# RWKV-7 recurrence: both base inverses sent and fetched on SyncE's queue, none on GpSimd's

### Which function is being tuned?

```python
def rwkv7_scan(r, w, k, v, kk, a, reverse):
    ...
    def step(state, inp):
        r_t, w_t, k_t, v_t, kk_t, a_t = inp
        sa = jnp.einsum('bhvk,bhk->bhv', state, kk_t)
        state = (state * w_t[:, :, None, :]
                 - sa[..., None] * (kk_t * a_t)[:, :, None, :]
                 + v_t[..., None] * k_t[:, :, None, :])
        return state, jnp.einsum('bhvk,bhk->bhv', state, r_t)
    ...
y = (rwkv7_scan(r_h, decay_h[0], k_dir[0], v_h, kk, a_h[0], reverse=False)
     + rwkv7_scan(r_h, decay_h[1], k_dir[1], v_h, kk, a_h[1], reverse=True))
```

### What was edited?

Before, SyncE sent and fetched XT (a = 0) and GpSimd sent and fetched X (a = 1), each as soon as `base` was done, through one helper. Now SyncE does both: store X, store XT, then wait for X's store and fetch X (two transfers), then wait for XT's store and fetch XT. The semaphores, the buffers and the waits for them stay. GpSimd goes from one `base` to the next, and its wait for the zeroed scratch goes with the helper, since SyncE has the same wait.

```diff
-        def send_inverses(eng, n, a, dst):
-
-            if n:
-                eng.wait_ge(base_in[a], 32 * n)
-            eng.dma_start(diagonal("inverses", a), XB[:, a]).then_inc(base_out[a], 16)
-            eng.wait_ge(base_out[a], 16 * (n + 1))
-            if a == 0 and n >= 2:
-                eng.wait_ge(u_mm, 2 * (n - 1))
-            if a == 1 and n:
-                eng.wait_ge(inv_mm, FILLS * (n - 1) + 8)
-            for e in range(2):
-                eng.dma_start(dst[rows(e), :, :], square("inverses", a, e)).then_inc(base_in[a], 16)
-
...
             def inverses(n):
+
                 sp.wait_ge(base_done, n + 1)
-                send_inverses(sp, n, 0, XT[n % 2])
+                for a in (1, 0):
+                    if n:
+                        sp.wait_ge(base_in[a], 32 * n)
+                    sp.dma_start(diagonal("inverses", a), XB[:, a]).then_inc(base_out[a], 16)
+                for a, dst in ((1, X), (0, XT[n % 2])):
+                    sp.wait_ge(base_out[a], 16 * (n + 1))
+                    if a == 0 and n >= 2:
+                        sp.wait_ge(u_mm, 2 * (n - 1))
+                    if a == 1 and n:
+                        sp.wait_ge(inv_mm, FILLS * (n - 1) + 8)
+                    for e in range(2):
+                        sp.dma_start(dst[rows(e), :, :], square("inverses", a, e)).then_inc(base_in[a], 16)
...
             for n in range(UNITS):
                 base(n)
-                if n == 0:
-                    pool.wait_ge(zeroed, 64)
-                send_inverses(pool, n, 1, X)
             pool.wait_ge(v_in[0], V_SUM * TILES + 16)
```

### What did one profiled run look like?

How to read it: one execution, slowest core, us unless ns; L and a number is a source line. 1 busy time by engine, 2 the same in 40 slices (tenths; PEclk the granted TensorE clock), 3 DMA queues, 4 the chain that set the end, 5 groups by cost and what they waited for, 6 DMA issues and landing times.

```text
span 1646.3 us, 26004 instructions
## 1 busy us (share of the span) xinstructions
PE 1473.4 (89%) x11264; PEld 738.0 (45%) x11264; DVE 525.4 (32%) x725; ACT 237.0 (14%) x473; POOL 217.2 (13%) x381
## 2 busy tenths in 40 slices
PE   5999987988998699599998998998989989989987
PEld 2444444788887555433433334334334324324322
DVE  8755633566665355401011011011001101101104
ACT  1343311112221112110100100000000000000002
POOL 6122413433444130000000000000000000000000
PEclk7999989999999799599999999999999999999999
DMA  8144475666764671489999999999999999999994
GB/s 265 49 169 153 153 250 168 147 133 140 162 134 68 182 292 42 204 331 424 427 425 422 428 426 424 426 426 425 424 428 424 424 430 424 423 427 426 424 424 187
DMA packets 158437, 500.37 MB, mean 304 GB/s; under 512 B 97264, under 2 KB 106608, under 8 KB 125584
## 3 DMA queue, kind: packets, MB, share of 16 engines
q1 hardware_dynamic: 150912, 474.04, 73.7%
q0 software_dynamic: 7440, 25.06, 5.5%
HBM read 470.76 MB, written 28.31 MB: 303 GB/s over the span
## 4 chain that ended last, share of the span: by engine, by line
PE 32%; DMA 23%; DVE 2%; issue 1%; ACT 1%; DVEq 0%; SPq 0%
DMA ring<-in_exp_w_up 23%; PE pD L1518 14%; PE pG L1479 6%; PE pU L1499 5%; PE pX L1467 4%; PE pG L1499 3%; DVE res L1627 1%; DVE hid L1645 1%; PE pX L1506 1%; ACT hidT L1588 0%; DVE res L1663 0%; ACT xin L1571 0%; PE pX L1535 0%; ACT xin L1603 0%; ACT L1606 0%
## 5 line engine op out<-in xcount | busy, mean ns | idle before, releaser
L1645 DVE TENSOR_TENSOR hid<-silu,pU 128x512 f32<-128x512 f32 x32 | 20.6, 684 | 775.9 <-PE pU L1499 775.9
L1499 PE MATMUL pU<-ring,xin 128*64 128x512 f32 x768 | 173.8, 596 | 35.8 <-DMA ring<-in_exp_w_up 35.8
L1499 PE MATMUL pG<-ring,xin 128*64 128x512 f32 x768 | 173.0, 600 | 12.9 <-DMA ring<-in_exp_w_gate 12.3
L1518 PE MATMUL pD<-ring,hidT 128*64 128x512 f32 x768 | 167.9, 593 | 2.1 <-ACT hidT L1588 2.1
L1479 PE MATMUL pG<-yexp,scatter 128*128 128x512 f32 x256 | 124.4, 618 | 3.5 <-DVE res L1627 1.9
L1499 PEld LDWEIGHTS pU<-ring,xin 128*64 128x64 f32 x768 | 52.2, 137 | 155.7 <-issue 90.8
L1499 PEld LDWEIGHTS pG<-ring,xin 128*64 128x64 f32 x768 | 53.4, 138 | 119.6 <-issue 98.9
L1518 PEld LDWEIGHTS pD<-ring,hidT 128*64 128x64 f32 x768 | 55.4, 137 | 107.7 <-issue 107.0
L1627 DVE TENSOR_TENSOR res<-res,pG 128x512 f32<-128x512 f32 x128 | 87.0, 687 | 45.9 <-PE pG L1479 45.9
L1479 PEld LDWEIGHTS pG<-yexp,scatter 128*128 128x128 f32 x256 | 40.6, 188 | 87.2 <-DVE res L1627 63.0
L1467 PEld LDWEIGHTS pX<-pick,y 128*128 128x128 f32 x512 | 61.1, 199 | 5.4 <-issue 3.4
(11 more groups left out here) (226 smaller groups left out, 1732.3 us busy)
## 6 DMA issues: line engine op xcount, KB each, us to landing
ring<-in_exp_w_gate SPq DMA_DIRECT2D x48, 2048.0 KB, 35.0
ring<-in_exp_w_up SPq DMA_DIRECT2D x48, 2048.0 KB, 27.8
ring<-in_exp_w_down SPq DMA_DIRECT2D x48, 2048.0 KB, 28.8
lent_slot<-in_exp_w_up SPq DMA_DIRECT2D x16, 2048.0 KB, 20.5
lent_slot<-in_exp_w_gate SPq DMA_DIRECT2D x16, 2048.0 KB, 31.8
lent_slot<-in_exp_w_down SPq DMA_DIRECT2D x16, 2048.0 KB, 34.0
lent_slot<-in_rw_w_in SPq DMA_DIRECT2D x8, 1024.0 KB, 13.1
scratch_sw<-tok POOLq DMA_DIRECT2D x8, 512.0 KB, 3.8
```

The source lines that it names most:

```text
L1499: mm = pe.matmul(psum[f // 2][HEAD * s:HEAD * s + HEAD, :], xin[:, k, e, :], w[:, FF * r + HALF * f:FF * r + HALF * f + HALF], start=k == ...
L1518: mm = pe.matmul(pD[h][HEAD * s:HEAD * s + HEAD, :], hidT[:, j, c, HEAD * s:HEAD * s + HEAD], w[:, 4 * half + 2 * s + c % 2, HALF * h:HALF ...
L1645: dve.tensor_tensor(hid[:, j, :], silu[:, j, :], pU[j][:, :], ALU.mult).then_inc(hid_done, 1)
```

### How long did it take before?

| | |
|---|---|
| median of 3 runs | 1648.02 us (1647.74 to 1654.43) |
| profiled execution: its time, its span | 1648.11 us, 1646.3 us |
| TensorE, VectorE, ScalarE, GpSimd busy, share of the span | 89%, 32%, 14%, 13% |
| mean granted TensorE clock, share of full speed | 0.965 |
| DMA, mean over the span | 304 GB/s |
| software queue (GpSimd's), hardware queue (SyncE's), share of 16 DMA engines | 5.5%, 73.7% |

### What did the forecast say?

TensorE was taken to bound the recurrence, running dry only at three of eight unit starts. 7 + 1.3 + 1, about 9 us saved, gave 1639.0 us, range 1633.5 to 1646.0 in 8 of 10 cases.

### Faster or slower?

Run time stayed within half a per cent, down by 0.33%.

Over 20 runs of each kernel the median fell from 1648.23 us (1644.59 to 1656.19) to 1643.68 us (1638.71 to 1649.66): a ratio of 0.9967, 95% interval 0.9953 to 0.9980. The kernel is faster by 4.6 us by the medians, a third of a per cent. The profiled execution took 1639.20 us with a span of 1637.4 us, one of the fastest of its kernel, where the profiled one of before lay at the middle of its runs; so the two traces stand 8.9 us apart, about twice the real difference, and part of this study is to find out which part of that is the change.

The account below looks back on a forecast made before the run.

Parts of the forecast that it names:

- Unit 7 decides: At unit 7's start, TensorE's 9.0 us without work was to shrink by some 7 us, most of the gain.
- The term of 7 us: At unit 7's start, fetches on one queue ahead of the big transfers would land by about 543.5 us, saving some 7 us.
- The sharing of the DMA engines: At unit 7, X landed 10.7 us later while the norm's rows and 4 MB of w_out filled the DMA engines.
- The 1.3 us of unit 3 moves all later units: At unit 3's start, TensorE's 1.3 us without work would go and every later unit would start earlier.
- About 1 us from the clock: After the two long idle stretches, first products run at a lower clock; a shorter gap may give back about 1 us.
- What unit 6 gains is swallowed: Unit 6's gain of 1 to 3 us is mostly lost, since unit 7's inverse hangs on unit 5's scores.
- The way to the other side: Queued transfers delay XT and the scores store, 1 to 2 us at eight starts, about 1657 us; slower by over 0.5%: 0.07.
- two small terms: In the sum of about 9 us: 1.3 us from unit 3's start and 1 us from TensorE's clock.

### Why the prediction had the direction right and the size too large

**The main cause.** The kernel became faster by 4.6 us (1648.23 to 1643.68 us, ratio 0.9967, interval 0.9953 to 0.9980) because the inverse X of the last unit, unit 7, no longer crosses the DMA engines beside the tail loads that SyncE issues at the same moment, above all about 2 MB of them (the last v tile, two norm rows and g2). While GpSimd's queue carried X, it took 10.76 us from the issue of its last piece to TensorE's first product (8.99 us when only units 0 to 6 were moved to SyncE's queue); with both inverses on SyncE's queue, in front of those loads, it took 5.37 and 5.32 us. Two runs show that this is the cause and not the earlier issue. With the kernel before left as it was, X still on GpSimd's queue, but all of SyncE's tail loads (these 2 MB and the 4 MB of w_out) held back until X had landed, that took 5.47 us and the time was 0.9956 (0.9940 to 0.9972) of that before: all of the gain. Adding that hold to the changed kernel gave nothing more (0.9969, 0.9955 to 0.9983).

**Unit 7 decides: right.** The prediction looked for 7 us at unit 7 out of 9 in all. With only unit 7 moved to SyncE's queue the ratio was 0.9955 (0.9937 to 0.9973); with only units 0 to 6 moved it was 0.9985 (0.9968 to 1.0002). It put X and XT back 12 us after the end of the inversion; two profiles of the changed kernel show 12.28 and 12.26 us. The term of 7 us was too large, though, because it was read off one trace that was high. Its way from inversion to first product was 18.99 us; with unit 7's X still on GpSimd's queue it took 16.15 us when units 0 to 6 were moved and 16.64 us when only w_out was held back. Against the 12.3 us of the changed kernel that makes 3.9 to 6.7 us, and the medians say 4.6 us. The earlier issue is the smaller part: 8.23 us became 6.91 us in the pair of traces, but the three other profiles with X on GpSimd's queue have 7.16 to 7.35 us.

**The sharing of the DMA engines: right in kind.** The prediction named w_out together with the norm's rows. With w_out alone held back, 9.29 us passed from X's last issue to the first product and the time did not move (0.9998, 0.9984 to 1.0012); so by difference the 2 MB carry most of it. They were not held alone. The Trainium skill, "DMA: Bandwidth & Descriptors", section "Issuing engines are not separate DMA queues", says that transfers issued from several engines run on the same 16 DMA engines and interleave, and its section "Queues, rings and completion order" says that each DMA engine takes turns between the queues at packet granularity. The trace agrees for the middle of X's crossing: between 545.5 and 547 us GpSimd's queue moved 54 packets and SyncE's 52, and alone GpSimd's moved 81 in 1.5 us. It is not all of it: from 542.5 to 544 us GpSimd's queue moved 18 packets and SyncE's 115, and with only units 0 to 6 moved to SyncE's queue GpSimd's moved 3 packets from 546 to 547 us, between two bursts of X's packets, where SyncE's moved 77. Why it stood back then, no run here shows.

**The 1.3 us of unit 3 moves all later units: wrong.** This is the step that failed. Unit 3 did start earlier (405.95 us after 407.77), and the next unit started at 442.92 us where it had started at 442.90: the lead was used up inside unit 3. VectorE before and then after, waiting for the key tile:

```profile
418.40 1.22 DVE L997 TENSOR_TENSOR BK<-lent_slot 64x1024 f32<-64x1024 f32 x1 [1.09 <-DMA lent_slot<-scratch_kd]
```

```profile
417.33 1.22 DVE L993 TENSOR_TENSOR BK<-lent_slot 64x1024 f32<-64x1024 f32 x1 [1.84 <-DMA lent_slot<-scratch_kd]
```

And the stretch from 407 to 443 us, before and then after (TensorE's granted clock is the third number from the end):

```profile
407.00:443.00 36.00, 31.35 (x802) 28.94 (x804) 23.21 (x32) 7.49 (x24) 14.92 (x35) 1.00 0.64 146
```

```profile
407.00:443.00 36.00, 31.83 (x774) 29.30 (x772) 22.66 (x30) 7.50 (x24) 12.23 (x32) 0.95 0.71 140
```

VectorE came sooner to keys that landed only about 1 us sooner, so its wait grew by 0.75 us. The granted clock over the stretch was 0.95 where it had been 1.00; in the 4 us from 423.95 us on, around a gap of 1.72 us in TensorE's work, it was 0.68, a mixture of the two levels, 1.2 and 2.4 GHz. The kernel before kept 1.00 through a gap of 2.34 us at that place, so why the clock fell stays open. From unit 3's first product to unit 4's TensorE was busy for 32.8 us where it had been 31.3 us, and idle for 4.2 where it had been 3.9 us: most of the lead went to the lower clock.

The other profiles show how little of this is the change's doing. There are eight profiles: four of kernels that send X of units 0 to 6 from GpSimd (the kernel before, and it with only unit 7 moved, with the tail loads held, with w_out held), four of kernels that send it from SyncE (the changed kernel twice, with the hold added, and with unit 7 left on GpSimd's queue). TensorE waited before unit 3 in two of the first four (1.34 and 2.33 us) and in two of the second (2.70 and 2.01 us), so the change did not take this wait away. The clock over unit 3 was 0.95 in two of the first four and in all of the second, and 1.00 in the other two. On average unit 3 started at 409.2 us in the first four and at 407.1 us in the second, unit 4 at 445.2 and 444.4 us, unit 5 at 479.7 and 480.0 us, and unit 7's inversion ended at 533.1 and 533.2 us. So no lead is seen from unit 5 on. These ends run from 529.4 to 536.9 us, so that a shift of 1 us could hide in them, and so it could in the time with only units 0 to 6 moved (0.9985, 0.9968 to 1.0002). The 2.2 us by which the inversion ended earlier in the first trace of the changed kernel lie within this scatter. This, with 6.7 us at unit 7, is why the two traces stand 8.9 us apart and the medians 4.6.

**About 1 us from the clock: wrong at unit 7.** The first 58 products of unit 7 took 3.36 us before and 3.35 us after, at a granted clock of 0.50 and 0.52, the level of 1.2 GHz, after 9.0 us and after 6.2 us without work. With only unit 7 moved TensorE had been idle for 2.03 us, the clock was 0.64 and they took 2.74 us. At unit 6 they fell from 3.36 to 1.91 us (0.50 to 1.00, the level of 2.4 GHz), where it is worth nothing.

**What unit 6 gains is swallowed: right.** It started 3.5 us earlier, and of the 8.95 us of idle time before unit 7 there were still 6.23 us left. Unit 7's inverse hangs on scores made in unit 5, so a TensorE that is early at unit 6 waits longer at unit 7. With the tail loads held back and GpSimd's queue kept, TensorE did not wait before unit 6 at all, and 8.21 us before unit 7.

**The way to the other side** was that XT comes later in every unit and holds up the store of the scores behind it. XT did come later in the median (5.9 us from issue to landing after 4.8), but unit 6's fetches were all issued by 506.8 us, ahead of the scores' store at 509.05 us, so the store waited for nothing. In two profiles with XT behind X unit 3 waited 2.0 and 2.7 us for XT, but the old order has such waits too (1.34 and 2.33 us). Whether moving units 0 to 6 costs a little stays open: measured side by side, the kernel with unit 7 alone moved took 1642.95 us and the one with all moved 1645.89 us, ratios 0.9955 (0.9937 to 0.9973) and 0.9973 (0.9960 to 0.9986), and these intervals overlap. The price put on this side was low by its own terms: 1 to 2 us at each of eight starts make 8 to 16 us, 1656 to 1664 us, and "about 1657" is the low end.

**The chances.** Just over half went to a gain of more than 0.5%, on a sum of 9 us whose two small terms were not seen and whose large one came from the upper end of its scatter. The measured 0.33% lies within half a per cent. The forecast of 1639.0 us was 4.7 us too low; the range, up to 1646.0 us, was wide enough to hold 1643.68 us. That the profiled execution of the changed kernel took 1639.20 us, nearly the forecast, is luck: it was the second fastest of 20.

### What carries over to other kernels?

Before moving a small transfer that the next stage waits for to another queue, look at what else the DMA engines carry at that moment: here one wait in front of loads that TensorE and VectorE did not use until over 30 us later (issued from 536.73 us on, first used by VectorE at 574.09 us; GpSimd's earlier use of two of them was not on the path) gave as much as rearranging all sixteen inverses. Bulk loads for a later stage belong behind the last transfer that the critical path waits for; here, on one queue, the order of issue did that without a further wait. Count a shift at an early unit only if the chain that feeds the late one starts from it, and do not take the size of a gain of a few us from one pair of traces when the start of that chain scatters by as much.

### What did the runs show of the hardware that I had not expected?

The same 5.2 MB of small pieces make far more packets on SyncE's queue. Queues over the whole span, before and then after (packets, MB, share of 16 engines):

```profile
q1 hardware_dynamic: 150912, 474.04, 73.7%
q0 software_dynamic: 7440, 25.06, 5.5%
```

```profile
q1 hardware_dynamic: 184064, 479.29, 76.6%
q0 software_dynamic: 5776, 19.82, 3.6%
```

1,664 packets left GpSimd's queue and 33,152 came to SyncE's, twenty times as many, and the engines' share rose by 2.9 points on one and fell by 1.9 on the other. The stores of the inverses landed after 4.3 us in the median with all of them on SyncE's queue, against 5.5 us for those that GpSimd had issued and 3.2 us for those that SyncE had issued before.
